# A decoder step on one core: the value columns of sliding attention multiplied while the inputs are being turned

**Profile.** One profiled execution on the slowest core, in us unless ns is written; L12 is line 12 of the kernel. 1 busy time (PEld: TensorE's weight loads), 2 busy tenths in 40 slices (PEclk: granted clock), 3 DMA queues, 4 the chain that ended last, 5 costly groups with the idle time before them and its releaser, 6 DMA issues.

```text
span 1029.5 us, 17722 instructions
## 1 busy us (share of the span) xinstructions
PE 964.9 (94%) x6944; PEld 596.7 (58%) x6944; DVE 512.0 (50%) x1071; ACT 357.9 (35%) x894; POOL 246.0 (24%) x291
## 2 busy tenths in 40 slices
PE   7999999998998998899999998999899979999995
PEld 6876787888444856433334766657648654333332
DVE  0245530376748678333222555784188783323227
ACT  3335532020001534234333353655214542443323
POOL 3550000052500012555210016400000025552130
PEclk9999999999999998899999999999999987999998
DMA  9836101172206166899999504441237166999977
GB/s 319 193 108 227 42 1 34 49 205 82 72 0 172 43 283 220 293 353 418 412 418 397 195 22 99 90 155 42 74 132 286 42 241 206 351 415 414 417 210 179
DMA packets 78060, 203.61 MB, mean 198 GB/s; under 512 B 19128, under 2 KB 44384, under 8 KB 68880
## 3 DMA queue, kind: packets, MB, share of 16 engines
q1 hardware_dynamic: 61568, 153.44, 40.8%
q0 software_dynamic: 16400, 48.93, 15.3%
HBM read 184.46 MB, written 25.92 MB: 204 GB/s over the span
## 4 chain that ended last, share of the span: by engine, by line
PE 73%; DVE 13%; DMA 6%; ACT 4%; issue 3%; POOL 1%; SPq 0%; DVEq 0%; POOLq 0%; ACTq 0%
PE PS L1658 15%; PE PS L1445 10%; PE PS L1088 9%; PE PS L1675 7%; PE PS L1192 6%; PE PS L1476 3%; DMA x<-y_tok 2%; PE PS L1646 2%; ACT arena L2064 2%; PE PS L1111 2%; DMA arena<-in_moe_w_in_dram 2%; PE PS L1916 2%; PE PS L1072 1%; PE PS L1906 1%; PE PS L1153 1%
## 5 line engine op out<-in xcount | busy, mean ns | idle before, releaser
L1658 PE MATMUL PS<-ring,arena 128*32 128x512 f32 x696 | 137.6, 592 | 0.5 <-DMA arena<-in_moe_w_in_dram 0.5
L2064 ACT ACTIVATE arena<-PS 32x520 f32<-32x520 f32 (+9 forms) x155 | 76.7, 505 | 176.1 <-PE PS L1088 43.0
L1658 PE MATMUL PS<-arena 128*32 128x512 f32 x600 | 108.4, 605 | 2.0 <-issue 2.0
L1088 PE MATMUL PS<-xT,ring 128*128 128x260 f32 x416 | 95.2, 390 | 4.3 <-DVE arena L2566 3.1
L3154 DVE COPY arena<-PS 128x256 f32<-128x256 f32 x24 | 10.2, 425 | 173.6 <-PE PS L1666 173.6
L1088 PEld LDWEIGHTS PS<-xT,ring 128*128 128x128 f32 x416 | 79.5, 193 | 19.1 <-DVE arena L2566 5.1
L2363 ACT ACTIVATE arena<-PS,lnc 128x128 f32<-128x128 f32 x184 | 66.9, 468 | 38.0 <-PE PS L1646 38.0
L1658 PEld LDWEIGHTS PS<-ring,arena 128*32 128x32 f32 x696 | 37.1, 110 | 55.1 <-issue 50.2
L848 POOL TENSOR_TENSOR rstd<-rstd,small 128x1 f32<-128x1 f32 (+1 forms) x20 | 13.5, 675 | 225.2 <-DVE rstd L2854 225.2
L1675 PE MATMUL PS<-ring,arena 128*32 128x512 f32 x408 | 65.4, 595 | 0.6 <-DVE arena L3154 0.6
L1192 PE MATMUL PS<-ring,xT 128*128 128x256 f32 (+2 forms) x336 | 65.2, 354 | 0.0
(11 more groups left out here) (444 smaller groups left out, 1833.7 us busy)
## 6 DMA issues: line engine op xcount, KB each, us to landing
ring<-in_moe_w_in_dram SPq DMA_DIRECT2D x29, 1024.0 KB, 11.7
arena<-in_moe_w_in_dram SPq DMA_DIRECT2D x25, 1024.0 KB, 10.5
ring<-in_moe_w_out_dram SPq DMA_DIRECT2D x17, 1024.0 KB, 11.4
ring<-in_w_in_even_dram SPq DMA_DIRECT2D x11, 1024.0 KB, 12.3
xT<-in_moe_w_in_dram SPq DMA_DIRECT2D x10, 1024.0 KB, 11.5
arena<-in_moe_w_out_dram SPq DMA_DIRECT2D x9, 1024.0 KB, 11.0
xT<-in_moe_w_out_dram SPq DMA_DIRECT2D x6, 1024.0 KB, 13.7
y_tok<-in_c_zeros_dram POOLq DMA_DIRECT2D x8, 512.0 KB, 11.1
```

The costliest lines, as they stand in the source:

```text
L1088: mm = pe.matmul(o[out_rows, 512 * h:512 * h + HALF], lhs(k), rhs(k)[:, HALF * h:HALF * h + HALF], start=(k == 0), stop=(k == nk - 1))
L1658: mm = pe.matmul(o[group(q), 0:512], xT_[:, k, group(q)], w(q, k), start=(k == 0), stop=(k == KD - 1), **quarter(q))
L2064: return act.activation(dst, src, ACT.Copy)
```

**Starting point.**

| | before |
|---|---|
| time, median of 3 runs | 1032.1 us (1026.12 to 1035.33) |
| span of the profiled execution | 1029.5 us |
| PE (TensorE matmul) busy | 964.9 us, 94% |
| DVE (VectorE) busy | 512.0 us, 50% |
| ACT (ScalarE) busy | 357.9 us, 35% |
| POOL (GpSimd) busy | 246.0 us, 24% |
| chain that ended last | PE 73%, DVE 13%, DMA 6%, ACT 4% |
| granted TensorE clock, 0 to 66 us | 1.00 of full speed |
| DMA engines' share, 14 to 49 us | 0.95 |

**Reference program.**

```python
def even_project(x, pos, w_in):
    B, S, _ = x.shape
    offs = [int(o) for o in np.cumsum(EVEN_SPLITS)[:-1]]
    qa, ka, va, qr, kr, vr, g = jnp.split(x @ w_in, offs, axis=-1)
    qa = rope(qa.reshape(B, S, SWA_HEADS, SWA_HEAD_DIM), pos)
    ka = rope(ka.reshape(B, S, SWA_KV_HEADS, SWA_HEAD_DIM), pos)
    va = va.reshape(B, S, SWA_KV_HEADS, SWA_HEAD_DIM)
    ...
```

**Modification.** SyncE requests the first tile of the inputs, then the `va` half of piece 2, then the other tiles (the fourth last), then the `ka` half of piece 2, and then piece 0 and the others. TensorE multiplies each tile's values as listed in `FIRST_VALUES` ("T" turns a tile, "v" multiplies one). ScalarE copies the values out before the first swap. The projection of `va` behind `ka` is gone. GpSimd requests the two rotary tables once the fourth tile has landed.

```diff
+FIRST_PIECE = 2
+FIRST_VALUES = [("T", 0), ("v", 0), ("T", 1), ("T", 2), ("v", 1), ("T", 4), ("T", 3), ("v", 2), ("v", 4), ("v", 3)]
@@ def psum_jobs():
-    jobs += [("xT", -1, t) for t in range(NT)]
-    jobs += [("qa", j) for j in range(4)] + [("ka",), ("va",)]
+    jobs += [("xT", -1, t) for t in range(3)] + [("va",)] + [("xT", -1, t) for t in range(3, NT)]
+    jobs += [("qa", j) for j in range(4)] + [("ka",)]
@@ the pieces of weights
-    ein_last = [("qa", 1), ("qa", 3), ("va",), ("qr", 1), ("qr", 3), ("kr", 1), ("kr", 3),
+    ein_last = [("qa", 1), ("qa", 3), ("ka",), ("qr", 1), ("qr", 3), ("kr", 1), ("kr", 3),
                 ("vgs",), ("vgs",), ("vgs",), ("vgs",)]
-    for i, last in enumerate(ein_last):
+    for i, last in sorted(enumerate(ein_last), key=lambda p: (p[0] != FIRST_PIECE, p[0])):
@@ SyncE
-            for t in range(NT):
+            def load_x(t):
                 src = io["x_prompt"][0, t * P:t * P + P] if t < 4 else io["x_sample"].rearrange("b s d -> (b s) d")
                 sp.dma_start(x[0:ROWS[t], t, :], src).then_inc(x_in[t], 16)
+
+            load(ident[:, :], io["c_ident"], "ident_in")
+            load_x(0)
@@ load_piece
+                if name == ("ein", FIRST_PIECE):
+                    sp.dma_start(wview(name)[:, :, P:2 * P], src[:, :, P:2 * P]).then_inc(s["first_values"], 16)
+                    for t in (1, 2, 4, 3):
+                        load_x(t)
+                    src, dst = src[:, :, 0:P], wview(name)[:, :, 0:P]
+                    sp.dma_start(dst, src).then_inc(slot_landed[slot], 16)
+                    return
@@ GpSimd
+            pool.wait_ge(x_in[3], 16)
             load(cosf[:, :], io["c_cos"], "rope_in")
             load(sinf[:, :], io["c_sin"], "rope_in")
@@ TensorE
+            def first_values(t):
+
+                key = ("va",)
+                o = open_(key) if t == 0 else pair(key)
+                pe.wait_ge(s["first_values"], 16)
+                taken(pe, ("xT", -1, t))
+                w = wview(("ein", FIRST_PIECE))
+                for k in range(KD):
+                    mm = pe.matmul(o[0:ROWS[t], t * P:t * P + P], xT[:, k, tile_cols(t)], w[:, k, P:2 * P], start=(k == 0), stop=(k == KD - 1))
+                if t == FIRST_VALUES[-1][1]:
+                    close(mm, key)
+
             pe.wait_ge(s["ident_in"], 16)
-            for t in range(NT):
-                transpose_x(-1, t)
+            for what, t in FIRST_VALUES:
+                if what == "T":
+                    transpose_x(-1, t)
+                else:
+                    first_values(t)
@@
             chunk(("ka",), ("ein", 2), plain(("ein", 2), 0))
-            tokens(("va",), ("ein", 2), range(NT), slice(P, 2 * P))
@@ ScalarE
-            take_xT(-1)
+            take_xT(-1, [0, 1, 2, 4, 3])
@@
+            def take_first_values():
+                key = ("va",)
+                full(act, key)
+                copy(v_tok[:, 0:4, 0:P], pair(key)[:, 0:512].rearrange("p (t n) -> p t n", t=4))
+                free(copy(v_tok[0:8, 4, 0:P], pair(key)[0:8, 512:640]), key)
+
+            take_first_values()
             for i in range(5):
                 swap(i)
             act.wait_ge(s["rope_done"], 5)
             for kv in range(2):
                 ins = copy(kaD[64 - 64 * kv:128 - 64 * kv, kv, :], kaD[64 * kv:64 * kv + 64, kv, :])
             ins.then_inc(s["keys_copied"], 1)
-            key = ("va",)
-            full(act, key)
-            copy(v_tok[:, 0:4, 0:P], pair(key)[:, 0:512].rearrange("p (t n) -> p t n", t=4))
-            free(copy(v_tok[0:8, 4, 0:P], pair(key)[0:8, 512:640]), key)
```

More of the change, by code:

```diff
@@ L584, in decoder_step @@
                  "var_ready", "rstd_ready", "x_ready", "last_ready", "swapped", "rope_done", "keys_copied", "negmax_ready", "probs_ready",
-                 "vec_step", "pool_step", "g_exp", "qd_ready", "vm_ready", "q_state_zero", "q_state_ready", "gated_ready",
+                 "vec_step", "pool_step", "first_values", "g_exp", "qd_ready", "vm_ready", "q_state_zero", "q_state_ready", "gated_ready",
                  "row_neg", "row_probs", "window_zero", "router_neg", "router_exp", "moe_exp",
@@ L703, in load @@
                 sp.dma_start(dst, src).then_inc(s[signal], 16)
-            load(ident[:, :], io["c_ident"], "ident_in")
-            for t in range(NT):
+            def load_x(t):
                 src = io["x_prompt"][0, t * P:t * P + P] if t < 4 else io["x_sample"].rearrange("b s d -> (b s) d")
                 sp.dma_start(x[0:ROWS[t], t, :], src).then_inc(x_in[t], 16)
+            load(ident[:, :], io["c_ident"], "ident_in")
+            load_x(0)
             def released(n):
```

**Forecast.** TensorE was taken to bound the kernel where the change acts. Queries 8.6 us late, less 1.5 us behind the keys and 0.4 us of a wait, gave +6.7 us: 1038.5 us, range 1033 to 1043.

**Outcome.** Change in run time: +0.87%.

| | before | after |
|---|---|---|
| time, median (9 runs each) | 1028.19 us (1024.92 to 1037.4) | 1039.95 us (1035.69 to 1045.39) |
| ratio to before | 1 | 1.0087, 95% interval 1.0061 to 1.0114 |
| span of the profiled execution | 1029.5 us | 1043.7 us |
| PE busy | 964.9 us | 972.6 us |
| mean granted TensorE clock | 0.975 | 0.968 |

The account below looks back on a forecast made before the run.

Parts of the forecast that it names:

- The mechanism: Start of TensorE's work: 9.15 us of value products move ahead of the projections, mostly delaying the first query projection; no work removed.
- The wait behind the keys: Behind the key projection: TensorE stands about 7.5 us during the keys' rotation, where it had worked 9; saves 1.5 us.
- one short wait of 0.4 us: TensorE's 0.46 us wait for the copy of the values, claimed saved and summed as 0.4 us.
- The late start of the queries: Front: value half lands near 8 us, then 5.42 us of turns and 9.15 of products; queries at 22.6 us, 8.6 late.
- The weights: Front: first query weights, one more MB of traffic behind, land at 16 to 18 us, in time.
- The other side: Front and later stages: products fill unseen input waits, queries start near 18 us, weight waits absorb the rest; about 1030 us.

**Why the prediction was right.**

It gave 1038.5 us, with a range of 1033 to 1043, and a loss of 6.7 us; the kernel took 1039.95 us, and 0.87% of 1028 us are 9 us (6.3 to 11.7). The mechanism held and one term was too small. That the time came within 1.5 us of the forecast is luck in part: the forecast stood on a median of 1032.1 us before, which over nine runs is 1028.19 us; 6.7 us more than that would be 1034.9 us.

**The main cause.** The value products were not removed but moved, and they had been useful where they stood: for 9.15 us they kept TensorE busy while ScalarE and VectorE rotated the keys, which takes 7.5 us from the end of the key projection. At the front there was hardly any idle time to put them in, about 1.3 us between 5.3 and 14 us. Behind the keys TensorE now waits 7.58 us, in which it does nothing. With the first retention queries put into that wait, and nothing else altered, the wait fell to 0.57 us, and of the 9.01 us that the changed kernel was behind at the first projection of the retention keys 1.24 were left; the ratio fell from 1.0087 to 1.0018 (0.9991 to 1.0045). The same exchange in the kernel before gained nothing (ratio 1.0029).

**The wait behind the keys.** Forecast: about 7.5 us idle instead of 9.15 us of work, 1.5 us and one short wait of 0.4 us saved. Measured: idle 7.58 us, and the stretch from the query start to the retention queries shortened by 1.72 us. Right.

**The late start of the queries.** Forecast: 8.6 us late, at 22.6 us. Measured: 10.55 us late, at 24.56. This is the step that was mis-sized, by 2 us. The value products were priced by what they took at 49 us in the kernel before, 9.15 us for five tiles, about 1.83 for each. At the front the first tile's took 3.76 us, 1.93 more; the smaller differences (products from 8.37 instead of 8 us on, a gap of 0.28 us, turns quicker by 0.45 us) about cancel. The instructions of that line, after the change (duration in ns, least, median, most):

```profile
L1151 PEld LDWEIGHTS PS<-ring,xT x80: 85/192/339, 8.3 to 24.3; 128*128 128x128 f32 x64, 128*8 128x8 f32 x16
L1151 PE MATMUL PS<-ring,xT x80: 272/276/550, 8.4 to 24.5; 128*128 128x128 f32 x64, 128*8 128x128 f32 x16
```

A pass took 550 ns at worst and 276 by the median: TensorE's first work of the program ran at half its later speed. The clock column reads 1.00 there only because the trace has no clock record that early: its first is a rise to full speed (2.4 GHz) at 13.80 us (11.19 us in the kernel before), and the weight loads quicken at that moment, from 230 to 188 ns. The Trainium skill, "TensorE: Matmul & The Clock Gate", section "What's actually happening", says that the array starts at the lower of its two clocks, 1.2 GHz, and falls back to it when it idles; the factor of two agrees. The rows before the change held a hint of it: the first tile's eight turns took 1.94 us and the 32 of the four others 5.42 us, 0.24 against 0.17 us for each, and the products now stand in that slow stretch. The other side of this, that a long wait costs clock behind it, was not in the sum: 1.89 us behind the 7.58 us. It was made up for, by luck, by the fall of 1.69 us that the profiled execution of the kernel before had at 89 us and the changed one did not; the same stage took 7.28 us in every other execution profiled.

**The weights.** Forecast: the first query weights land at 16 to 18 us, in time. The trace has GpSimd's next request, which waits for them, at 17.04 us. Right. With the products put back behind the keys and the requests as changed, the queries started when these weights landed, at 16.60 us, and the kernel took 1.0038 times the time before (1.0007 to 1.0068). The later weights are thus a cost, but a hidden one in the change as made.

**The other side.** The strongest way to end not slower was that the turns hold unseen waits that the products fill, with the queries near 18 us, and that later stages absorb the rest. They did not: the queries started at 24.56 us, and the later stages took nothing back: the 9.01 us at the first projection of the retention keys match the ratio of 1.0087.

**The rotary tables.** The prediction gave this part no term of its own. Rightly for the change: with the tables requested first the changed kernel's queries started at 24.79 us, 0.2 us from where they did. In the kernel before, alone, the later request brought them from 14.01 to 12.88 us (one execution). So the one part of the change that helps, helps only where TensorE waits for the first weights, and the moved products took that wait away.

**What to carry to other kernels.**

Before work is moved off an engine's chain, ask what other engine works beside it: if its successor waits for that, the moved work leaves a hole as long as that other engine's work still takes (7.58 us here, for 9.15 us of products), and the place that it is moved to must have idle time to gain anything. Price the front of a program by rows of the front, as TensorE's first products cost twice what the same ones cost later. A small part of a change (here the place of two table requests) can be worth more alone than beside the rest.

**What the runs showed of the hardware.**

- A wait of 7.6 us on TensorE brought the granted clock down each time, and the 32 passes behind it took 9.17, 8.71 and 9.32 us in three kernels instead of 7.28. Both waits of 2.70 us were followed by a fall too. Shorter ones were in some executions and not in others: a wait of 1.56 us ahead of the first queries cost 1.68 us, and the wait of 1.86 us ahead of the fourth retention projection cost 1.69 us in the kernel before and nothing in the changed one and the six others.
- The clock column does not show the half-speed start: it reads 1.00 from 0 us on, while the first tile's passes took 550 ns and later ones 276. The traces' own clock records begin with a rise to full speed, at 9.01 to 17.20 us in the eight executions profiled, though TensorE began its work at 5.1 to 5.5 us in all. Two executions with the same front differ by 2.2 us in this; what sets the moment no row here shows. In the kernel before the rise came while TensorE had done nothing but turns.
